# A sample gate's weight chunks move to the opening of a hybrid attention, S5 and retrieval layer

**Profile.** How to read it: one execution, slowest core, us unless ns; L and a number is a source line. 1 busy time by engine, 2 the same in 40 slices (tenths; PEclk the granted TensorE clock), 3 DMA queues, 4 the chain that set the end, 5 groups by cost and what they waited for, 6 DMA issues and landing times.

```text
span 2607.3 us, 23666 instructions
## 1 busy us (share of the span) xinstructions
PE 2218.9 (85%) x9004; PEld 1303.3 (50%) x9004; DVE 1536.4 (59%) x2413; ACT 204.3 (8%) x383; POOL 894.8 (34%) x828
## 2 busy tenths in 40 slices
PE   8999999988779999998998876877767777778777
PEld 6666667752228888787883332333323333223322
DVE  7799840110037776667966666566666666655655
ACT  0111110210000000001111000000000000000000
POOL 0111110110002353424537544454444554435542
PEclk9999999998899999999998999999999999999989
DMA  5233357979999999999899999999999999999997
GB/s 214 78 138 111 131 221 273 368 309 421 419 398 421 419 421 422 421 421 415 361 385 398 422 421 422 422 421 421 419 416 421 411 418 421 416 423 414 414 422 323
DMA packets 138234, 952.21 MB, mean 365 GB/s; under 512 B 16417, under 2 KB 19233, under 8 KB 30113
## 3 DMA queue, kind: packets, MB, share of 16 engines
q0 software_dynamic: 101376, 725.66, 67.6%
q1 hardware_dynamic: 36770, 225.40, 21.9%
HBM read 943.10 MB, written 6.85 MB: 364 GB/s over the span
## 4 chain that ended last, share of the span: by engine, by line
DMA 48%; PE 21%; DVE 17%; POOL 8%; issue 5%; ACT 0%; SPq 0%; DVEq 0%; POOLq 0%; ACTq 0%
DMA arena<-in_peer_u,arena 37%; PE ps L624 7%; POOL arena L1499 6%; DMA arena<-in_peer_v,arena 5%; DVE arena L1931 5%; PE ps L686 4%; DMA arena<-in_w 3%; DMA arena<-in_cache 3%; PE ps L601 2%; PE ps L835 1%; PE ps L768 1%; POOL arena L1462 1%; DVE arena L1867 1%; DVE arena L1848 1%; PE ps L644 1%
## 5 line engine op out<-in xcount | busy, mean ns | idle before, releaser
L1082 PE MATMUL ps<-arena 128*128 128x512 f32 x1952 | 918.2, 622 | 280.1 <-DVE arena L1945 266.3
L1931 DVE CUSTOM_DVE_ANT_0 arena<-arena 128x2048 f32<-128x2048 f32 x256 | 585.9, 2291 | 441.4 <-DMA arena<-in_peer_u,arena 441.2
L1082 PEld LDWEIGHTS ps<-arena 128*128 128x128 f32 x1952 | 372.5, 198 | 825.5 <-issue 825.2
L601 PE MATMUL ps<-arena 128*128 128x256 f32 (+1 forms) x2560 | 570.9, 384 | 8.1 <-DVE arena L1894 5.5
L601 PEld LDWEIGHTS ps<-arena 128*128 128x128 f32 x2560 | 487.7, 191 | 83.2 <-DVE arena L1894 5.9
L1499 POOL DMA_INDIRECT arena<-in_peer_u,arena x256 | 323.2, 1263 | 586.1 <-DVE arena L1931 544.0
L1499 POOL DMA_INDIRECT arena<-in_peer_v,arena x256 | 305.5, 1194 | 104.4 <-issue 70.4
L1462 POOL DMA_INDIRECT arena<-in_peer_u,arena x64 | 90.1, 1408 | 376.2 <-PE ps L925 179.1
L624 PE MATMUL ps<-arena 128*128 128x320 f32 x768 | 216.3, 437 | 0.0
L1848 DVE CUSTOM_DVE_ANT_0 arena<-arena 128x2048 f32<-128x2048 f32 x64 | 146.3, 2292 | 75.0 <-DMA arena<-in_peer_u,arena 74.8
L1867 DVE SCALAR_TENSOR_TENSOR arena<-arena 128x2048 f32<-128x2048 f32 x63 | 148.2, 2352 | 55.5 <-DMA arena<-in_peer_v,arena 53.2
(11 more groups left out here) (261 smaller groups left out, 1426.7 us busy)
## 6 DMA issues: line engine op xcount, KB each, us to landing
arena<-in_w SPq DMA_DIRECT2D x188, 1024.0 KB, 9.5
arena<-in_cache POOLq DMA_DIRECT2D x48, 768.0 KB, 8.1
arena<-in_cache POOLq DMA_DIRECT2D x16, 1024.0 KB, 7.7
arena<-in_w SPq DMA_DIRECT2D x16, 768.0 KB, 8.5
arena<-in_peer_u,arena POOLq DMA_INDIRECT x320, 17.2
arena<-in_peer_v,arena POOLq DMA_INDIRECT x320, 18.4
out_kv<-arena SPq DMA_DIRECT2D x4, 960.0 KB, 10.1
arena<-in_xT SPq DMA_DIRECT2D x4, 640.0 KB, 7.8
```

What stands on the lines that cost most here:

```text
L601: ins = pe.matmul(out, lhs(k), rhs(k), start=(k == 0), stop=(k == n - 1))
L1082: ins = pe.matmul(ps[:, b0 + q, :], diag[:, e % DIAGS, :], vb[v][:, q * 512:(q + 1) * 512], start=False, stop=True, skip_group_check=True)
L1931: dve.tensor_tensor_reduce(ub[k], ub[k], htok[n // EXPERTS], 1.0, 0.0, ALU.mult, ALU.add, act_[:, place:place + 1]).then_inc(u_used, 1)
```

**Timings so far.**

| stretch, us | TensorE busy, us | VectorE busy, us | granted clock | share of DMA engines | GB/s |
|---|---|---|---|---|---|
| 0 to 60 | 52.57 | 44.12 | 1.00 | 0.58 | 215 |
| 60 to 120 | 57.24 | 47.58 | 1.00 | 0.21 | 77 |
| 200 to 300 | 100.00 | 91.03 | 1.00 | 0.33 | 123 |
| 300 to 420 | 114.70 | 54.29 | 0.97 | 0.63 | 232 |
| 420 to 540 | 114.27 | 12.49 | 1.00 | 0.82 | 311 |
| 560 to 700 | 108.40 | 5.33 | 0.91 | 0.98 | 402 |

**Task.**

```python
z = jnp.einsum('bld,dn->bln', x, w_in)
u, q, k, v, gate_s, gate_a = jnp.split(z, IN_SPLITS, axis=-1)
ssm_out, ssm_state = _s5_branch(u, h0, ...)
attn_out, new_kv = _prompt_attention(q, k, v)     # or _sample_attention, with the caches
merged = (jax.nn.sigmoid(gate_s) * jnp.einsum('bln,nd->bld', ssm_out, w_branch_ssm)
          + jax.nn.sigmoid(gate_a) * jnp.einsum('bln,nd->bld', attn_out, w_branch_attn))
mix = jnp.einsum('bld,de->ble', merged, w_out)
h = _layer_norm(DEEPNORM_ALPHA * x + mix, ln1_g, ln1_b)
f = _peer(h, ...)            # product-key retrieval: rows of two tables by index
y = _layer_norm(DEEPNORM_ALPHA * h + f, ln2_g, ln2_b)
```

**Modification.** The 16 chunks of `gate_s` move into the opening, three after each of its first four heads tiles and four after the fifth. Their sigmoid is stored to a DRAM scratch tensor from the region of `gT` that is free until the fifth step of the S5 stage, and is loaded back in the attention stage. The opening keeps six tiles instead of eight; the tiles behind it move up by two, so the first pair of heads has 14 fill tiles, two of them at once in two places. `gate_a` takes the place of `gate_s` in the second pair. The map from chunks to slots (`HOME`) follows.

```diff
-N_PRE = 8
+NH_PRE = 6
+PRE_ORDER = []
+for _x in range(NH_PRE):
+    PRE_ORDER += [("head", _x)] + [("gate", 3 * _x + _t) for _t in range(4 if _x == NH_PRE - 2 else 3)
+                                   if _x < NH_PRE - 1]
+N_GATE = KT
+N_PRE = NH_PRE + N_GATE
...
-HOME = (_U[:2] + _R) * 5 + _U[:2]
-HOME += _U[2:] + _R + _U[:2] + _R
-HOME += (_U + _R) * ((A_ALL - A_OUT) // (2 * RING))
+HOME = _U[:2] + _R[2:] + _R + (_U[:2] + _R)[:2] + _R + _U[:2]
+HOME += (_R + _U) * ((A_ALL - A_BS) // (2 * RING)) + _R
...
+FILL_AT = {0: (0, 1), 1: (2,), 2: (3, 4)}
+FILL_AT.update({x: (x + 2,) for x in range(3, SLOTS)})
...
+                if m == 2:
+                    sp.wait_ge(a_sig, 1)
+                    sp.dma_start(A["gate_scratch"], gate_new).then_inc(gate_out, 16)
...
+                if n == N_SSM + RING + 1:
+                    sp.wait_ge(gate_out, 16)
+                    sp.wait_ge(stored, 16)
+                    sp.dma_start(gate_sig, A["gate_scratch"]).then_inc(gate_back, 16)
...
-            for n in range(N_PRE):
+            for n, (kind, x) in enumerate(PRE_ORDER):
                 pe.wait_ge(wsem[n % RING], 16 * (n // RING + 1))
-                if n >= 2:
-                    pe.wait_ge(evac, n - 1)
+                if kind == "gate":
+                    halves(2, xT[:, x, SEQ:T], ring[:, n % RING, :], x == 0).then_inc(used, 1)
+                    continue
+                if x >= 2:
+                    pe.wait_ge(evac, N_GATE + x - 1)
...
+            pe.wait_ge(a_sig, 1)
...
                 if p == 0:
-                    heads_tile(x)
+                    for f in FILL_AT[x]:
+                        heads_tile(f)
...
                     if p == 0:
-                        heads_tile(8 + x // 2, (x % 2,))
+                        heads_tile(10 + x // 2, (x % 2,))
                     elif x == 0:
                         between(p, 8)
                     else:
-                        sample_gate(0, 2 * x - 2, 2 * x)
+                        sample_gate(2 * x - 2, 2 * x)
                 if p:
-                    sample_gate(0, 14, KT)
+                    sample_gate(14, KT)
...
-            sample_gate(1, 0, KT)
             pe.wait_ge(o_ready, 3 * PAIRS)
             pe.wait_ge(so_ready, QUADS)
             sample_product(A_BS, QUADS, 0, lambda t: so[:, t, SEQ:T])
...
+                elif x == KT - 1:
+                    act.wait_ge(used, n + 1)
+                    act.activation(gate_new.rearrange("p (b n) -> p b n", b=2), ps[:, 2:4, :],
+                                   ACT.Sigmoid).then_inc(a_sig, 1)
...
+            dve.wait_ge(gate_back, 16)
+            TT(halved(prod_a[:, 0, :]), halved(gate_sig), ps[:, 0:2, :], ALU.mult)
```

More of the change, by code:

```diff
@@ L92 @@
 PER_HEAD = 3 * NG
-N_PRE = 8
+NH_PRE = 6
[5 more added lines that the diff above has]
+N_PRE = NH_PRE + N_GATE
+assert len(PRE_ORDER) == N_PRE and N_PRE % 2 == 0
 N_SSM = N_PRE + 3 * QUADS
@@ L100 @@
 FILL = 4
-O_FILL = N_PRE + 2 * QUADS
-N_X = QUADS + QKV_TILES
+O_FILL = NH_PRE + 2 * QUADS
+N_X = QUADS + QKV_TILES + N_GATE
 N_GLU = N_X + QUADS // 2
-A_GS, A_GA, A_BS = 0, KT, 2 * KT
+A_GA, A_BS = 0, KT
 A_BA = A_BS + QUADS
@@ L122 @@
 TURN = [HOME[:c].count(HOME[c]) + (N_GLU // RING if HOME[c] < RING else 0) + 1 for c in range(A_ALL)]
-RING_USES = N_GLU // RING + HOME.count(0)
-assert all(HOME.count(k) == HOME.count(0) for k in _R)
+RING_USES = [N_GLU // RING + HOME.count(k) for k in _R]
 LAST_IN = [max(c for c in range(A_ALL) if HOME[c] == k) for k in range(2 * RING)]
@@ L151 @@
 SLOTS = 12
-assert FILLS == SLOTS
+FILL_AT = {0: (0, 1), 1: (2,), 2: (3, 4)}
+FILL_AT.update({x: (x + 2,) for x in range(3, SLOTS)})
+assert FILLS == SLOTS + 2
 GATES_AT = {0: (0,), 1: (1,), 3: (2,), 5: (3,), 6: (4,), 7: (5,), 8: (6, 7)}
@@ L294, in layer_kernel @@
         assert r.at <= lo_fin
+        att_end = r.at
         def at(lo, *shape):
             return Region(arena, lo, COLS).take(*shape)
+        gate_new = at(lo_g + 4 * T, HALF)
+        gate_sig = at(att_end, HALF)
         segs = [lo_qkv + (PER_HEAD * j + 1) * T for j in range(NJ)]
@@ L338, in layer_kernel @@
         r = Region(arena, lo_acc, lo_m)
-        sig_a = r.take(2, HALF)
+        sig_a = r.take(HALF)
         prod_a = r.take(2, HALF)
@@ L393, in layer_kernel @@
         first_stored = sem("first_heads_stored")
+        gate_out, gate_back = sem("gate_put_away"), sem("gate_brought_back")
         used = sem("tile_multiplied")
@@ L497, in _ @@
                 for j in range(2):
-                    if m == SSM_AT["head", PER_HEAD * (j + 1) - 1 - N_PRE] + RING:
+                    if m == SSM_AT["head", PER_HEAD * (j + 1) - 1 - NH_PRE] + RING:
                         store_kv(j, N_PRE + m - RING + 1)
+                if m == 2:
+                    sp.wait_ge(a_sig, 1)
+                    sp.dma_start(A["gate_scratch"], gate_new).then_inc(gate_out, 16)
                 if kind == "head" and x % 2 == 0 and x // 2 + 1 < QUADS:
@@ L602, in matmuls, with halves @@
                 return ins
-            for n in range(N_PRE):
-                pe.wait_ge(wsem[n % RING], 16 * (n // RING + 1))
-                if n >= 2:
-                    pe.wait_ge(evac, n - 1)
+            def halves(bank, lhs, chunk, first):
+                for b in range(2):
+                    for c in range(2):
+                        ins = pe.matmul(ps[c * SAMPLE:(c + 1) * SAMPLE, bank + b, :], lhs,
+                                        chunk[:, c * HALF + b * 512:c * HALF + (b + 1) * 512],
+                                        start=first, stop=True, skip_group_check=True)
+                return ins
+            for n, (kind, x) in enumerate(PRE_ORDER):
+                pe.wait_ge(wsem[n % RING], 16 * (n // RING + 1))
+                if kind == "gate":
[3 more added lines that the diff above has]
+                    pe.wait_ge(evac, N_GATE + x - 1)
                 for t in range(KT):
@@ L610, in _ @@
                         pe.wait_ge(x_in[t // 4], 16)
-                    ins = pe.matmul(ps[:, n % 2, 0:T], slot(n % RING)[:, t, :], xT[:, t, :], start=(t == 0),
+                    ins = pe.matmul(ps[:, x % 2, 0:T], slot(n % RING)[:, t, :], xT[:, t, :], start=(t == 0),
                                     stop=(t == KT - 1))
                 ins.then_inc(used, 1)
+            pe.wait_ge(a_sig, 1)
             def tile(kind, x, parts=(0, 1)):
@@ L682, in heads_tile @@
                 if 0 in parts:
-                    pe.wait_ge(wsem[f % RING], 16 * ((N_SSM + f) // RING + 1))
+                    pe.wait_ge(wsem[(N_SSM + f) % RING], 16 * ((N_SSM + f) // RING + 1))
                     pe.wait_ge(evac, N_SSM + f)
                 for t in range(min(parts) * KT // 2, (max(parts) + 1) * KT // 2):
-                    ins = pe.matmul(ps[:, 7, 0:T], slot(f % RING)[:, t, :], xT[:, t, :], start=(t == 0),
+                    ins = pe.matmul(ps[:, 7, 0:T], slot((N_SSM + f) % RING)[:, t, :], xT[:, t, :], start=(t == 0),
                                     stop=(t == KT - 1))
@@ L828, in new_values @@
                                   start=(g == 0), stop=False, skip_group_check=True)
[L830 to L838, removed]
             def sample_product(n, steps, bank, lhs, first=0):
@@ L845, in sample_product, with sample_gate @@
                     halves(bank, lhs(t), chunk_at[k], t == 0).then_inc(used, 1)
-            def sample_gate(g, lo, hi):
-                sample_product((A_GS, A_GA)[g], hi, 2 + 2 * g, lambda t: xT[:, t, SEQ:T], lo)
+            def sample_gate(lo, hi):
+                sample_product(A_GA, hi, 4, lambda t: xT[:, t, SEQ:T], lo)
             pe.wait_ge(evac, N_SSM)
@@ L961, in at @@
                     n = 3 * k + t
-                    pe.wait_ge(wsem[n % RING], i * (3 * 16) + 16 * (RING_USES + n // RING + 1))
+                    pe.wait_ge(wsem[n % RING], i * (3 * 16) + 16 * (RING_USES[n % RING] + n // RING + 1))
                     return slot(n % RING)
@@ L989, in _ @@
                 k = t % RING
-                pe.wait_ge(wsem[k], 16 * (RING_USES + (N_MERGE - N_B + t) // RING + 1))
+                pe.wait_ge(wsem[k], 16 * (RING_USES[k] + (N_MERGE - N_B + t) // RING + 1))
                 pe.wait_ge(resid, t + 1)
@@ L1032, in query_tile @@
             def query_tile(k):
-                pe.wait_ge(wsem[k % RING], 16 * (RING_USES + (N_OUT - N_B + k) // RING + 1))
+                pe.wait_ge(wsem[k % RING], 16 * (RING_USES[k % RING] + (N_OUT - N_B + k) // RING + 1))
                 pe.wait_ge(qh_ready, k + 1)
@@ L1108, in _ @@
         def _(act):
-            for s, n in ((qh_ready, 2), (sx_ready, 2), (bt_ready, 1), (g_ready, 1)):
+            for s, n in ((qh_ready, 2), (sx_ready, 2), (bt_ready, 1), (g_ready, 1), (evac, N_GATE)):
                 act.sem_inc(s, n)
@@ L1122, in evacuate @@
                 act.activation(dst, ps[:, bank, 0:T], ACT.Copy).then_inc(evac, 1)
-            for n in range(N_PRE):
-                act.wait_ge(used, n + 1)
```

(30 more changed lines are left out.)

**Predicted.** It took TensorE as the limit in the opening and the first pair's attention, and transfers as the limit behind the attention. Sum: 11 + 19 - 38 = -8 us, so about 2604 us, between 2590 and 2616.

**Effect.** Change in run time: +0.18%.

The kernel became slower: 2617.3 us (median of 13 runs, 2611.09 to 2620.73) against 2611.02 us for the kernel before in the same comparison (13 runs). The ratio is 1.0018, with a 95% interval of 1.001 to 1.0027. The profiled execution took 2619.34 us with a span of 2617.4 us and a mean granted clock of 0.949.

What follows compares the result with a forecast made beforehand.

Steps and rivals of the forecast that it cites:

- 11 us more in the opening: Opening, paced by TensorE: 16 chunks add 29.2 us, two tiles fewer save 17.7; less 2.2 of waiting, plus 1.5 for late chunks.
- 19 us more for two fill tiles: Attention of the first pair of heads, limited by TensorE: two more tiles at 8.97 us each, plus a short eviction wait.
- 38 us back from the second pair of heads and the chunks: About 42 us from dropping the 16 chunks behind the attention, less 8 for a drained queue, plus 4 for fewer competing loads.
- to give the second pair 4 us back: Second pair of heads: 4 us shorter because fewer loads compete with the cache loads.
- The products behind the attention: Stage after the second pair: 34 us shorter, from about 42 us for the 16 chunks less some 8 us for the drain.
- the queue would drain: End of the attention: the next product's loads are issued only then, so the queue empties first, costing some 8 us.
- The strongest way to the other side: End of the attention: queue empty so long that only 22 us come back against 30 us of costs, giving 2620 us.
- The chain behind the products: All that follows the products: starts earlier by the gain and does not change, 0 us.

**Why the prediction was wrong.**

The prediction was 2604 us: 11 us more in the opening, 19 us more for two fill tiles, and 38 us back from the second pair of heads and the chunks (1 MB pieces of weights) behind it. It gave 0.66 to a faster kernel and a range of 2590 to 2616 us. The kernel took 2617.3 us and was 0.18% slower than before (0.1 to 0.27%). The main cause of the slowdown: the change left SyncE's loads in an order in which the queue stands idle twice, once in the second pair (3 to 5 us) and once at the end of the attention (some 8 to 9 us). With both undone, and everything else of the change kept, the kernel took 2602.51 us, 0.9968 of the kernel before (0.9955 to 0.998). The second of these had been reckoned, with 8 us. The first had not, and the second pair, with 4 us less forecast and 5.7 us more measured, is the largest part of the miss: 9.7 of the 18.1 us between the sum (-8 us) and the profiled executions (+10.1 us).

By stages, from the timelines of TensorE, one profiled execution of each kernel. The first three columns of runs are the kernel before, the change, and the change with its slots in the order in which they come free; then the change with the next product's loads issued early, both together, and the change with the two tiles kept in the opening. All in us.

| stage | predicted | before | change | slot order | early loads | both | tiles back |
|---|---|---|---|---|---|---|---|
| up to the first S5 tile | +11 | 80.6 | 95.4 | 92.7 | 92.8 | 92.2 | 108.9 |
| S5 stage and first pair | +19 | 411.4 | 430.0 | 429.1 | 429.1 | 429.8 | 412.1 |
| second pair | -4 | 130.8 | 136.5 | 131.7 | 134.9 | 131.6 | 133.3 |
| products behind the attention | -34 | 71.8 | 39.8 | 39.7 | 31.1 | 32.1 | 39.6 |
| all that follows | 0 | 1912.9 | 1915.8 | 1916.6 | 1918.2 | 1915.7 | 1915.8 |
| median of the kernel | -8 | 2611.0 | 2617.3 | 2612.2 | 2607.2 | 2602.5 | 2614.4 |

The profiled executions of the kernel before and of the change are 10.1 us apart, the medians 6.3 us, so the stages hold some 4 us that the medians do not. Point by point:

- The opening (six tiles and 16 chunks for eight tiles, forecast at 11 us more) was right in its mechanism. In the profile of the change it is 14.8 us longer, but in three other runs with the same opening 11.6 to 12.2 us. Chunks ran at 1.79 us where 1.82 was reckoned. In the change's profile the last tile waited 1.99 us for its weights and then took 10.57 instead of 8.88 us, which the other three did not show.
- The two tiles that became fill in the first pair were right: 18.6 us against 19. That TensorE is the limit in both places is borne out by the run with the two tiles kept in the opening: 13.5 us more there (16.0 to 16.7 against the three other runs), 17.9 us less in the S5 stage and first pair, and no difference in the total that the intervals can tell (1.0012 against 1.0018). These runs show neither a gain nor a cost of moving the tiles.
- The step that failed was to give the second pair 4 us back "because fewer loads compete with the cache". It took 5.7 us more. The prediction counted how many loads there were, and not when SyncE could issue them. The new slot map sent the third and fourth chunk to the ring slots that the last two tiles of the S5 output gate (GLU) hold, and SyncE, which issues in program order, stood 59.1 us before the third while the slots of the first two tiles came free. In the 57 us before the last GLU tile is done the engines moved 262 GB/s instead of 302, two chunks less, and these then competed with the cache loads in the stretch behind, where the engines were busy all the time (422 GB/s from 613 to 633 us). With the order mended the stretch moved 304 GB/s, and the pair took 131.7 us. With the early loads as well it was 301 GB/s and 131.6 us, while the three runs with the change's order had 262 to 268 GB/s and 133.3 to 136.5 us.
- The 4 us did not come with the mended order either: 131.7 us are 0.8 more than before, though no load of the next product was issued before the pair's end, and with six such loads issued it was 131.6 us (behind the 57 us the engines then moved 403 instead of 350 GB/s). So the number of loads that the prediction counted did not set the length of the pair.
- The chain of waits shows where the pair lost its time. In it the landings of the last cache loads of the second pair follow each other, with start and length in us; first before, then in the change:

```profile
567.76 10.96 DMA arena<-in_cache
...
579.96 16.82 DMA arena<-in_cache
...
598.01 16.83 DMA arena<-in_cache
```

```profile
601.92 14.22 DMA arena<-in_cache
...
618.02 16.30 DMA arena<-in_cache
...
635.55 16.83 DMA arena<-in_cache
```

- The last of them has landed 122.9 us behind the end of the first pair before, and 127.0 us in the change: 4.1 of the 5.7 us. With the mended order it is 123.8 us, with the early loads as well 123.7; in the two other runs with the change's order 125.4 and 125.5.
- TensorE's clock has a smaller part. Beside the waits for the cache it fell in the kernel before as well (0.83 from 580 to 600 us, and 16 matmuls of the gate in 5.94 us; in the change 0.83 from 613 to 633 us and 5.82 us; at 1.00, which is 2.4 GHz, they take 3.65 us; averages below 1.00 mix this level with that of 1.2 GHz), but there the next landing ends the wait. Behind the last landing, 32 matmuls of the gate took 8.32 us in the change (0.82 from 653 to 662 us) and 7.09 us before, at 1.00: 1.2 of the 5.7 us.
- The products behind the attention gave 32.0 us instead of 34. That the queue would drain was seen, and sized at 8 us. The stretch of 9 us at 62 GB/s and the 10.25 us wait behind it are this term, and its size was right: without the drain the products took 8.7 us less, and 7.6 us less with the mended order. What the prediction missed is that this cost was no part of the idea: with four loads issued ahead of the wait the 10.25 us fell to 0.37, the products ended 31.1 us behind the attention, and the kernel was at 0.9984 of the kernel before (0.9973 to 0.9995). That the run with both repairs came out near the forecast of 2604 us is chance, for the forecast had these 8 us in it and that run has not.
- The strongest way to the other side that was named came near in its number, but not by its mechanism. It was a queue that stays empty at the end of the attention, so that only 22 us come back against 30 of costs, and 2620 us. In the profile 26 us come back (32.0 - 5.7) against 33 (14.8 + 18.6); but the products gave 32 of the 34 us, and the rest was lost in the second pair, for which no way to the other side was named. The order of SyncE's loads stood in the diff, and no step of the sum walked through it.
- The chain behind the products was to stay as it was. At their end the change is 7.2 us behind; the merge of the prompt starts 9.0 us later (793.18 against 784.17 us), and the end comes 10.1 us later. Of the 1.8 us up to the merge, 0.8 lie in the output projection, of which 11 chunks lie ready in one run, where there were 13, and 0.9 in the queries behind it.

That the transfers are the limit in these stretches agrees with the Trainium skill, "Perfetto Trace Analysis", section "Roofline": when only one core of a pair is active, its 16 DMA engines bound it, at about 435 GB/s together. The windows shown here in which the engines are busy all the time move 406 to 422 GB/s.

What stays open: how much the slot order alone is worth in the whole time. By the ratios it is 0.15% without the early loads (1.0018 to 1.0003) and 0.16% with them (0.9984 to 0.9968), some 4 us each time, but the intervals overlap within each pair. With the early loads the executions themselves part better: eight of nine took at most 2604.49 us with the mended order, ten of twelve at least 2605.63 us without it. Open is also why all that follows the products took 2.9 to 5.3 us more in all five runs than in the one profile of the kernel before.

**What to carry to other kernels.**

Work taken out of a stretch that transfers limit is worth its bytes only if the queue stays full without it: walk through the loads in program order, and ask at each what it waits for and which free slots stand behind it. A wait that the whole engine needs (here for the end of a stage) goes behind every load that does not need it. And a map from pieces to slots should hand out slots in the order in which they come free; one that is only free of conflicts may hold up all that follows.

**What the runs showed of the hardware.**

A cache load of 0.75 or 1 MB landed after 4.5 us at best and after 16.8 us at the end of the second pair, although GpSimd issues these loads on a queue of its own: the 1 MB chunks that SyncE had queued shared the engines with it. From 580 to 612 us of the kernel before, the engines moved 13.46 MB at 421 GB/s, of which 5.92 MB were on GpSimd's queue and 7.51 MB on SyncE's. This fits the Trainium skill, "DMA: Bandwidth & Descriptors", section "Queues, rings and completion order", by which each engine takes turns between the queues that have work for it.
